# Routing on an un-normed x, and expert chunks requested during the attention, in a two-block transformer kernel

### What does this kernel compute?

```python
def rms_norm(x, g):
    xf = x.astype(jnp.float32)
    y = xf * lax.rsqrt(jnp.mean(xf * xf, axis=-1, keepdims=True) + EPS)
    return (y * g.astype(jnp.float32)).astype(x.dtype)

def hierarchical_moe(h, w_rg, b_rg, w_re, b_re, w_gate, w_up, w_down):
    ...
    g_prob = jax.nn.softmax((hf @ w_rg + b_rg).astype(jnp.float32), axis=-1)
    g_sel = jnp.argmax(g_prob, axis=-1)
    g_w = jnp.take_along_axis(g_prob, g_sel[:, None], axis=-1)
    e_logits = (hf @ w_re + b_re).astype(jnp.float32).reshape(-1, N_GROUPS, EXPERTS_PER_GROUP)
    e_in_group = jnp.take_along_axis(e_logits, g_sel[:, None, None], axis=1)[:, 0]
    top_p, top_i = lax.top_k(jax.nn.softmax(e_in_group, axis=-1), TOP_K)
    ...
    for grp in range(N_GROUPS):
        sl = slice(grp * EXPERTS_PER_GROUP, (grp + 1) * EXPERTS_PER_GROUP)
        hid = jax.nn.silu(jnp.einsum('td,edf->tef', hf, w_gate[sl])) * jnp.einsum('td,edf->tef', hf, w_up[sl])
        y = y + jnp.einsum('tef,efd->td', hid * combine[:, sl, None].astype(hid.dtype), w_down[sl])
    return y.reshape(b, s, d)

def first_block(x, p, ...):
        h = rms_norm(x, mix_norm_g[i])
        z = h @ w_in[i]
        ...
        merged = jax.nn.sigmoid(gate_r) * y_r + jax.nn.sigmoid(gate_s) * y_s
        x = x + merged @ w_out[i]
        x = x + hierarchical_moe(rms_norm(x, ffn_norm_g[i]), w_router_group[i], b_router_group[i],
                                 w_router_expert[i], b_router_expert[i], w_exp_gate[i],
                                 w_exp_up[i], w_exp_down[i])
        ple = rms_norm(p[i] @ w_ple[i], ple_norm_g[i])
        x = x + jax.nn.sigmoid(rms_norm(x, ple_gate_norm_g[i]) @ w_ple_gate[i]) * ple
```

### What does the change do?

The router and the gather work on x times the gain; the inverse root, one number for each token, is applied to the logits (L1999's place) and in the copy of the turned tokens. The logits are plain float32 products with the tokens on the partitions, so the split of the normed x, the router's weight split and the turn of the logits go. The parts of h of the first block lie compactly in half of HX, so that chunk 5 and, with the modulation input moved in A, chunk 1 are requested before the attention, chunks 4 and 0 and two of the fourth experts' pairs in the merge and at its end. The last block of the output weights is requested ahead of chunk 0. The 13 modulation steps that stood beside tiles of the branch outputs (10) and of the output projection (3) stand beside gate tiles. Three of the four embedding products are moved behind the rank product, and the copy of token rows behind the second gather.

```diff
+ALOFT = (1, 5)
...
+    plan.tile("logits", "dve")
     plan.tile("n_ffn", "act")
-    plan.block("w_router", t["w_r"], KD, 36)
-    plan.tile("router", "act")
-    plan.chunk("w_router", 0, KD, 0, 36, ("tile", len(plan.tiles)), len(plan.tiles))
-    plan.tile("logits", "dve")
...
+        HX_A = HX[:, 0, :, :].rearrange("p k n -> p (k n)").rearrange("p (a k n) -> p a k n", a=2, k=KD)
...
-        SG = cut(10240, 4, 512)
+        SG, SG_A = cut(10240, 4, 512), cut(12288, 4, S)
...
-        LT = A[0:36, 8960:8960 + S]
-        SC = cut(14336, 2, D)
+        WR, ROOTS = JUNK[:, 512:512 + KD * 36].rearrange("p (k n) -> p k n", k=KD), SM[:, 260:260 + ST]
+        SC = cut(10240, 2, D)
...
-            return (A[:, 10240:16384], ring[:, :, :].rearrange("p a n -> p (a n)"), HXW[:, 0:6 * CHUNK], SCR[:, :]
+            return (A[:, 10240:16384], ring[:, :, :].rearrange("p a n -> p (a n)"), HXW[:, 2 * CHUNK:8 * CHUNK], SCR[:, :]
...
-            return (LC[:, :], HXW[:, 6 * CHUNK:8 * CHUNK], BR[:, 0:2 * CHUNK])[m % OW]
+            return (LC[:, :], HXW[:, 0:2 * CHUNK], BR[:, 0:2 * CHUNK])[m % OW]
...
-            sp.dma_start(A[:, 14336:14336 + 2 * D], t["c_rows"]).then_inc(loaded_c, 16)
+            sp.dma_start(A[:, 10240:10240 + 2 * D], t["c_rows"]).then_inc(loaded_c, 16)
...
+            for n in range(RING, plan.n_before_moe):
+                if n == plan.block_at["w_Agate000"] + RING:
+                    for m in ALOFT:
+                        load_expert_part(m)
+                load_block(n)
+                if n == plan.block_at["w_Aout2"]:
+                    sp.wait_ge(tile_ready, plan.tile_at["Agate113"] + 1)
+                    load_expert_part(4)
+                    load_fourth(1)
+                if n == plan.block_at["w_Aout6"]:
+                    sp.wait_ge(mod_used, MOD_EARLY)
+                    sp.dma_start(WR, t["w_r"].rearrange("(k p) n -> p k n", p=P)).then_inc(router_loaded, 16)
+                    sp.wait_ge(merged, KD)
+                    load_expert_part(0)
                     load_fourth(0)
-                if n == NW - 1:
-                    load_fourth(1)
-                    sp.wait_ge(ple_ready, 4)
-                    load_fourth(2)
+                if n == 2 * RING:
+                    sp.dma_start(X[:, :, S:2 * S], t["ctxT"].rearrange("(k p) n -> p k n", p=P)).then_inc(loaded_ctx, 16)
+
+            for n in (2, 3):
+                for m in range(n - 2, n):
+                    wait_used([x for x in range(plan.n_before_moe) if x % RING == m][-1])
+                load_expert_part(n)
+            sp.wait_ge(tile_ready, plan.tile_at["Aout7"] + 1)
+            for n in (6, 7):
+                load_expert_part(n)
+            sp.wait_ge(ple_ready, 4)
+            load_fourth(2)
+            for n in range(NW, EXPERT_CHUNKS):
+                wait_expert_used(sp, n - NW)
+                load_expert_part(n)
             n0 = plan.n_before_moe
             for n in range(n0, plan.block_at["w_B0gv0"]):
                 if n < n0 + RING:
...
+            def route_products():
+
+                pe.wait_ge(router_loaded, 16)
+                logits, sums = open_tile("logits"), open_tile("n_ffn")
+
+                def logit(k):
+                    pe.wait_ge(gained, k + 1)
+                    for j in range(ST):
+                        mm = pe.matmul(logits[:, 36 * j:36 * j + 36], NS2[:, k, S + j * P:S + j * P + P], WR[:, k, :],
+                                       start=(k == 0 and j == 0), stop=(k == KD - 1), skip_group_check=True)
+                    return mm
+
+                def token_sums(k):
+                    for j in range(ST):
+                        mm = pe.matmul(sums[:, j:j + 1], NS2[:, k, j * P:j * P + P], ONES[:, 0:1],
+                                       start=(k == 0 and j == 0), stop=(k > 0), skip_group_check=True)
+                    return mm
+                for k in range(KD - 1):
+                    logit(k)
+                c["summed"] += 1
+                pe.wait_ge(summed, c["summed"])
+                token_sums(0)
+                logit(KD - 1).then_inc(tile_ready, 1)
+                c["squares"] += KD
+                pe.wait_ge(squares, c["squares"])
+                token_sums(KD - 1).then_inc(tile_ready, 1)
...
-            norm_tail("n_ffn", ns(S, NS2), S)
-            h_ready(1)
+            route_products()
...
-                if v >= 2:
-                    pe.wait_ge(h_copied, v - 1)
+                pe.wait_ge(h_copied, (v + 2) % 4 + 1)
                 for i in range(2):
                     for k in range(2):
...
                 mm.then_inc(rows_ready, 1)
+            def turn_tokens(i):
+
+                j, half = i // 2, i % 2
+                for d in range(4 * half, 4 * half + 4):
+                    mm = pe.transpose(PS[:, 4 + i, (d % 4) * P:(d % 4) * P + P], NS2[:, d, S + j * P:S + j * P + P],
+                                      IDENT)
+                mm.then_inc(h_turned, 1)
+            for i in range(2 * ST):
+                turn_tokens(i)
             pe.wait_ge(ple_loaded, 32)
             embed(0)
-            embed(1)
-            W = split_weights()
...
+            embed(1)
             token_rows(1)
+            embed(2)
+            embed(3)
...
             gather(0, 0)
+            gather(0, 1)
             token_rows(0)
-            gather(0, 1)
...
-            norm("n_ffn", KD, lambda k: X[:, k, 0:S], lambda k: NS2[:, k, 0:S], S, 1.0 / D, lambda k: f"Aout{k}")
+            ln_exp()
+            for k in range(KD):
+                norm_square(k, lambda k: X[:, k, 0:S], lambda k: NS2[:, k, 0:S], lambda k: f"Aout{k}")
+            inverse_root("n_ffn", ROOTS, 1.0 / D, ST).then_inc(rstd, 1)
             def copy_ple(v):
...
-            norm_high(S, where=NS2, behind={2: lambda: copy_ple(0), 4: lambda: copy_ple(1)})
-
...
-                act.activation(HT[:, i // 2, (i % 2) * 512:(i % 2) * 512 + 512], PS[:, 4 + i, :], ACT.Copy
-                               ).then_inc(h_copied, 1)
-
+                act.activation(HT[:, i // 2, (i % 2) * 512:(i % 2) * 512 + 512], PS[:, 4 + i, :],
+                               ACT.Identity, scale=ROOTS[:, i // 2:i // 2 + 1]).then_inc(h_copied, 1)
+
+            act.wait_ge(rstd, 4)
...
             turned(2)
             turned(3)
+            copy_ple(0)
...
+            copy_ple(1)
...
             copy_rows(1)
+            copy_ple(2)
+            copy_ple(3)
             copy_slots(0, 0)
+            copy_slots(0, 1)
             copy_rows(0)
-            copy_slots(0, 1)
...
+                        if L == "A":
+                            modulate_next(0)
...
+                        if L == "A" and hf:
+                            for j in range(4):
+                                split(f"{L}gate{b}{hf}{j}")
+                                if c["mod"][0] < 2 * MOD_EARLY:
+                                    modulate_next(0)
...
-                            if L == "A" and (j % 2 or b and not hf):
-                                modulate_next(0)
...
-                dve.tensor_copy(RX["logits"], bank("logits")[:, 0:36 * ST]).then_inc(freed["dve"], 1)
+                ps = bank("logits")
+                wait_rstd()
+                for i in range(ST):
+                    ins = dve.scalar_tensor_tensor(out=lg[:, i, :], in0=ps[:, 36 * i:36 * i + 36], scalar=ROOTS[:, i:i + 1],
+                                                   in1=ROUTER_BIAS, op0=ALU.mult, op1=ALU.add)
+                ins.then_inc(freed["dve"], 1)
...
-            step(dve.memset(HXW[:, 6 * CHUNK:8 * CHUNK], 0.0))
...
                 dve.nop().then_inc(x_ready, 1)
-                if j < 3:
-                    modulate_next(0)
+                dve.tensor_scalar(NS2[:, j, S:2 * S], X[:, j, 0:S], vec("ffn_g", j), None, ALU.mult
+                                  ).then_inc(gained, 1)
             assert c["mod"][0] == 2 * MOD_EARLY
-            split("n_ffn")
-            norm_split(S, lambda st, k: vec("ffn_g", k), where=NS2)
 
             step(dve.memset(RT[:, 448:544], 0.0))
```

More of the change, by code:

```diff
@@ L406, in program @@
             at += n
+        ROUTER_BIAS = BR[:, K1 + 64 + GROUPS_O + ENOUGH:K1 + 64 + GROUPS_O + ENOUGH + 36]
         PAST = RT[:, 608:608 + 32 * ENOUGH].rearrange("p (j e) -> p j e", j=ENOUGH)
@@ L452, in program @@
             sem("masks_ready"), sem("ranks_ready"), sem("rows_ready"), sem("rows_copied"), sem("overflow_ids_ready"))
+        gained = sem("x_times_gain")
         h_turned, h_copied = sem("h_turned"), sem("h_copied")
@@ L470, in program @@
                                                        sem("embedding_scaled"))
-        loaded_c, logits_copied = sem("loaded_c"), sem("logits_copied")
+        loaded_c, router_loaded = sem("loaded_c"), sem("router_loaded")
         c_again, silu_again, mod_used, mod_step = (sem("c_loaded_again"), sem("silu_c_again"), sem("w_mod_used"),
@@ L677, in _, with load_expert_part @@
                 load_block(n)
```

(65 more changed lines are left out.)

### Where does the old version spend its time?

One profiled execution on the slowest core, in us unless ns is written; L12 is line 12 of the kernel. 1 busy time (PEld: TensorE's weight loads), 2 busy tenths in 40 slices (PEclk: granted clock), 3 DMA queues, 4 the chain that ended last, 5 costly groups with the idle time before them and its releaser, 6 DMA issues.

```text
span 2012.5 us, 29050 instructions
## 1 busy us (share of the span) xinstructions
PE 1896.6 (94%) x11458; PEld 1506.7 (75%) x11458; DVE 1171.6 (58%) x2027; ACT 902.0 (45%) x1552; POOL 104.5 (5%) x156
## 2 busy tenths in 40 slices
PE   7989889888999999999999999999899899999999
PEld 7859854444877654688877888888778558998999
DVE  5657653234722365659886666666743455666665
ACT  5455332113663567732233432232374576445453
POOL 0000012221000000000100000000000000000000
PEclk9979899999999799999999999999999999999999
DMA  9616699999433002046644444555633013544553
GB/s 314 220 37 205 227 377 402 401 403 388 143 131 100 21 1 72 19 151 203 210 142 147 136 146 147 167 198 192 204 100 107 22 42 104 177 161 152 184 189 127
DMA packets 210824, 345.50 MB, mean 172 GB/s; under 512 B 13760, under 2 KB 158400, under 8 KB 209408
## 3 DMA queue, kind: packets, MB, share of 16 engines
q1 hardware_dynamic: 188592, 284.88, 41.0%
q0 software_dynamic: 21952, 57.97, 8.4%
q10 hardware_dynamic: 144, 0.79, 0.1%
HBM read 392.86 MB, written 1.05 MB: 196 GB/s over the span
## 4 chain that ended last, share of the span: by engine, by line
PE 79%; DVE 7%; DMA 6%; ACT 5%; issue 2%; SPq 0%; DVEq 0%; ACTq 0%
PE PS L843 20%; PE PS L844 20%; PE PS L845 20%; PE PS L971 3%; PE PS L1181 3%; DMA ring<-in_w_exp 2%; PE PS L987 2%; DMA HXW<-in_w_exp 2%; PE PS L999 2%; ACT CR L1407 2%; DVE CR L1830 2%; PE PS L977 1%; PE PS L1164 1%; PE PS L1209 1%; DMA A<-in_w_exp 1%
## 5 line engine op out<-in xcount | busy, mean ns | idle before, releaser
L1830 DVE TENSOR_TENSOR CR<-ring,CR 128x1024 fp32r<-128x1024 f32 x328 | 400.3, 1222 | 330.9 <-ACT CR L1407 320.8
L843 PE MATMUL PS<-HX,CR 128*128 128x256 f32 (+1 forms) x1512 | 507.4, 336 | 25.6 <-DVE HX L1879 11.8
L844 PE MATMUL PS<-HX,CR 128*128 128x256 f32 (+1 forms) x1512 | 497.0, 329 | 0.0
L845 PE MATMUL PS<-HX,CR 128*128 128x256 f32 (+1 forms) x1512 | 496.6, 328 | 0.0
L1407 ACT ACTIVATE CR<-ring 128x1024 fp32r<-128x1024 f32 x328 | 344.1, 1051 | 268.8 <-PE PS L845 267.1
L843 PEld LDWEIGHTS PS<-HX,CR 128*128 128x128 f32 x1512 | 291.0, 192 | 59.7 <-issue 34.0
L843 PE MATMUL PS<-AR,CR 128*128 128x256 f32 (+1 forms) x960 | 317.9, 331 | 9.4 <-DVE AR L1942 9.4
L844 PE MATMUL PS<-AR,CR 128*128 128x256 f32 (+1 forms) x960 | 317.0, 330 | 0.0
L845 PE MATMUL PS<-AR,CR 128*128 128x256 f32 (+1 forms) x960 | 316.9, 330 | 0.0
L844 PEld LDWEIGHTS PS<-HX,CR 128*128 128x128 f32 x1512 | 291.2, 193 | 28.5 <-issue 4.6
L845 PEld LDWEIGHTS PS<-HX,CR 128*128 128x128 f32 x1512 | 291.0, 192 | 24.4
(11 more groups left out here) (264 smaller groups left out, 2437.3 us busy)
## 6 DMA issues: line engine op xcount, KB each, us to landing
ring<-in_w_in SPq DMA_DIRECT2D x66, 1024.0 KB, 5.3
ring<-in_ffn_w SPq DMA_DIRECT2D x64, 1024.0 KB, 5.4
LC<-in_w_mod POOLq DMA_DIRECT2D x48, 512.0 KB, 4.0
BR<-in_w_mod POOLq DMA_DIRECT2D x48, 512.0 KB, 3.6
A<-in_w_exp SPq DMA_DIRECT2D x14, 1536.0 KB, 19.2
HXW<-in_w_exp SPq DMA_DIRECT2D x12, 1536.0 KB, 16.3
ring<-in_w_out SPq DMA_DIRECT2D x12, 1024.0 KB, 5.3
ring<-in_w_exp SPq DMA_DIRECT2D x8, 1536.0 KB, 18.3
```

The costliest lines, as they stand in the source:

```text
L843: pe.matmul(bank, wh, xh, start=start, stop=False, skip_group_check=skip)
L844: pe.matmul(bank, wh, xl, start=False, stop=False, skip_group_check=skip)
L845: return pe.matmul(bank, wl, xh, start=False, stop=stop, skip_group_check=skip)
L1830: dve.tensor_tensor(lo, src, hi, ALU.subtract).then_inc(lo_done, 1)
```

### How fast was the old version?

| what | before |
|---|---|
| time, median of 3 | 2011.61 us (2010.39 to 2012.87) |
| the profiled execution | 2014.3 us |
| its span in the trace | 2012.5 us |
| TensorE (PE) busy | 1896.6 us, 94% |
| VectorE (DVE) busy | 1171.6 us, 58% |
| ScalarE (ACT) busy | 902.0 us, 45% |
| mean granted TensorE clock | 0.975 of full speed |
| DMA moved | 345.50 MB, mean 172 GB/s |

### Did it help?

New time over old: 0.9959, so close to no change.

The kernel after takes 2002.89 us (median of six, 2001.53 to 2008.03) against 2011.95 us before: ratio 0.9959, 95% interval 0.9946 to 0.9972, a gain of 9.1 us. The two traces, spans of 1999.5 and 2012.5 us, differ by 13.0 us, because the trace of before is of an execution of 2014.3 us and that of after of one of 2001.67 us; they show where the time moved, and the medians say how much.

What follows compares the result with a forecast made beforehand. Three limits in turn: VectorE in the merge, the routing, then DMA from the first expert product. That product 15 us earlier plus 5 us from early transfers gives 20 us: 2011.6 - 20 = 1991.6, rounded to 1991 us, range 1981 to 2001.

Steps and rivals of the forecast that it cites:

- 7 us in the merge: In the merge, VectorE holds TensorE up; modulation steps moved beside gate tiles should hide, giving 7 us back.
- 8 us in the routing up to the first expert product: After Aout7, two short scalings replace norm, split, router product and turn: about 7 of 8 us go, token rows give 1.
- 5 us from expert weights moved ahead: About 8 MB, some 21 us of transfer, moved ahead of the routing removes the backlog; a part, 5 us, adds.
- 9 us of backlog at the first product: A 1.5 MB chunk alone takes 4.1 us but lands after 13.6 us, so about 9 us of requests stand ahead.
- The rate of the transfers: From the first expert product on, DMA is the limit: share 1.00, 381 GB/s.
- 87 matmuls lost in two stretches of 10 us: From 200 to 210 and 220 to 230 us, about 10 us lost where modulation steps stand beside short output tiles.
- tile by tile: In the routing, small products done tile by tile, part of why about 7 of 8 us go.
- The 1 us for the token rows: Ahead of the first expert product, the moved token rows give 1 us more.
- the late embedding products under VectorE's placing: Embedding products put behind the ranks run on a TensorE that has idled and fit under VectorE's placing.
- The rival for a slower time: Early chunks delay output weights in the same queue and late embeddings hold the gather: 2017 us; slower has chance 0.03.

### Why was the prediction wrong?

The forecast was 1991 us (its sum gives 1991.6), a gain of 20 us, from three terms: 7 us in the merge, 8 us in the routing up to the first expert product, and 5 us from expert weights moved ahead. The kernel took 2002.89 us against 2011.95 us (ratio 0.9959, 0.9946 to 0.9972). The direction was right; the sum was twice too large.

**The main cause of the gain.** The first expert product comes 11.1 us earlier (266.03 against 277.11 us), and the stage of experts, 223.1 against 224.1 us long, follows it. Of the 11.1 us, 6.9 lie between the end of Aout7 and that product, 3.8 in the merge and the output projection, 0.4 ahead of the merge. The 6.9 us come from the shorter routing, and a second trace of the kernel after has them too: from the end of Aout7 to the product 21.7 us pass in both, and 28.6 us before. With a delay put into the routing and the early requests kept, that product came 15.2 us later and the stage ended the same 15.2 us later. In these traces the gain at the end of the stage is 12.0 us; the medians give 9.1, so some 3 us of it belong to the executions that were traced (2014.3 and 2001.67 us).

**The step that failed most: the early requests as a gain of their own.** The forecast took 5 us for them, because 1.5 MB chunks landed 13.6 us after their request, which it read as 9 us of backlog at the first product. That median is of eight chunks from 215 to 345 us. The two requested ahead of the first product and the six behind it, in the kernel before (count, KB each, median us to landing):

```profile
A<-in_w_exp SPq DMA_DIRECT2D x2, 1536.0 KB, 9.2
```

```profile
A<-in_w_exp SPq DMA_DIRECT2D x6, 1536.0 KB, 16.9
```

So it says little of the moment of the first product. By then there was little left to request early: in the kernel before, half of the 8 MB (chunks 0 and 1 and a pair of the fourth experts) had also been requested ahead of the routing, and the last of the eight slots was requested at about 260 us, 17 us ahead of that product. Busy time from the start to the first product, before, after, and with the delay in the routing (start and end us; length, busy us and instructions of PE, PEld, DVE, ACT and POOL; PE clock, DMA share, GB/s):

```profile
0.00:277.11 277.11, 238.79 (x1630) 213.19 (x1634) 179.40 (x365) 132.75 (x261) 10.24 (x22) 0.92 0.62 216
```

```profile
0.00:266.03 266.03, 231.64 (x1640) 208.44 (x1644) 172.81 (x353) 129.00 (x251) 10.23 (x22) 0.95 0.66 230
```

```profile
0.00:281.20 281.20, 234.54 (x1640) 210.95 (x1644) 184.76 (x363) 129.06 (x251) 10.28 (x22) 0.92 0.63 218
```

By these rates the DMA engines had moved an estimated 59.9, 61.2 and 61.3 MB: with the early requests only some 1.3 MB more lie ready, and waiting longer adds nothing. All eight slots are then full, and no further chunk for them can be requested until chunk 0 is used: with the delay, the DMA engines moved nothing from 260 to 270 us (share 0.00). In that run, which has the early requests and a first product at 281.2 us, later than before the change, the stage lasted 223.2 us instead of 224.1: they give 0.9 us alone. Their use is another: with the requests put back late and the rest of the change kept, TensorE waited 5.2 us for a chunk in the first round, the stage ended 6.9 us later, and the kernel took 2008.4 us where the kernel after took 2005.19 us on the same chip. So before the change the routing and the transfers were nearly balanced. The shorter way to the first product alone gains about 5 us at the end of the stage (501.20 to 496.02 us), early requests alone about 1 us, both together 12.0 us. In the medians on that chip, against 2012.35 us before, the shorter way alone gains 4.0 us and both together 7.2 us. Adding the terms was wrong: the later of the two limits counts.

**The rate of the transfers held.** The forecast took DMA to be the limit of the stage at 381 GB/s, and 404 GB/s at a share of 1.03 from 280 to 300 us show the engines full there. The Trainium skill (Perfetto Trace Analysis, Roofline) says that a core alone is bounded by its 16 DMA engines at some 435 GB/s together. The 404 GB/s at a share of 1.03 lie a little under it and agree.

**The merge: 3.8 us, not 7, and not from less waiting.** The forecast counted 87 matmuls lost in two stretches of 10 us and put them down to modulation steps on VectorE that held TensorE up. But TensorE idled only 5.1 us of these 20 us (it was busy for 7.57 and 7.29 us), which is some 44 matmuls by the 86 that fit into 10 us; the rest was lost to a clock of 0.83 and 0.66. Busy time from the first gate product to the end of Aout7, before and after:

```profile
143.40:248.47 105.07, 97.98 (x768) 96.56 (x768) 76.69 (x119) 47.52 (x74) 4.07 (x7) 0.95 0.63 215
```

```profile
142.97:244.29 101.32, 94.04 (x771) 92.74 (x771) 78.53 (x125) 47.22 (x73) 4.07 (x7) 1.00 0.71 241
```

TensorE stood idle for 7.1 us of this stretch before and for 7.3 us after, so the moved steps saved no waiting between these two traces. The whole difference is busy time, 97.98 against 94.04 us for nearly the same products, at a clock of 0.95 and 1.00. In a second trace of the kernel after, the stretch took 102.5 us, 6.1 of them idle, at a clock of 0.97. The 2.4 us wait that the old places cost ahead of 205 us is gone, but eight of the 13 steps now stand behind the splits of the two branches and hold up the splits that follow. The chain of waits of the kernel after from 150 us:

```profile
151.23 1.13 DVE JUNK L2160
...
153.66 0.42 DVE AR L1971
154.08 1.13 DVE JUNK L2160
...
155.22 1.14 DVE CR L1851
156.36 0.34 DVE AR L1971
156.70 1.14 DVE JUNK L2160
```

Between the steps (L2160) stand the splits of a branch (L1971) and of weights (L1851), for which TensorE waits, once 1.5 and once 1.7 us: it runs 55 matmuls from 150 to 160 us and ran 81 before. With the steps put back in their old places and all else as after, it ran 81 there again, and the kernel took 2005.53 us against 2005.19 us, so the time shows nothing of their place. In that run the same busy 7.57 us from 200 to 210 us held 64 matmuls at a clock of 1.00, against 51 at 0.83 before. Why the clock was higher is not shown.

**The routing: 6.9 us for 8.** Two scalings, 0.43 us together, stand in the place of the norm, split and turn, as foreseen. But the 28 small logit products of the first seven tiles were not done tile by tile: they stand behind Aout7 in the program, and run there for 3.05 us (L1055 x28). So 5.5 us pass from the end of Aout7 to the routing, where 10.9 us passed before. The 1 us for the token rows did not come, as they still stand ahead of the first product (0.89 us). What came instead is in the gather: its 32 products took 3.57 us, at a clock of 1.00 from 260 to 270 us, where the first 16 alone had taken 3.59 us before. TensorE did the late embedding products under VectorE's placing, as forecast, but for the last 0.5 us: they end at 261.57 us (L1133), and the last step of the placing ends at 261.07 us:

```profile
260.72 0.35 DVE L2119 SCALAR_TENSOR_TENSOR A<-BR,SM,A 128x128 f32<-128x128 f32 x1
```

**The rival for a slower time.** Of the late embeddings holding the gather these 0.5 us are what the trace shows. Early chunks that delay the output weights do not show: with the requests put back late, the merge and the output projection took 101.3 us, as in the first trace of the kernel after.

### What carries over to other kernels?

Before adding gains of earlier compute and earlier transfers that meet at one point, ask which of the two comes last there and by how much: the terms do not add, and each may gain little without the other (5 and 1 us at the end of the stage here, 12 together). A latency from request to landing measured over a stretch with a standing queue is no backlog at the start of it; look at what has landed by the meeting point and count the free slots. Before putting lost matmuls down to a wait, count the idle time and the clock apart. Products that are meant to hide beside earlier tiles must also stand between these tiles in the program.

### What did the runs show of the hardware?

TensorE's granted clock after the same wait was not the same in two executions of the same kernel. In both, TensorE waits 2.5 us for a merged part, up to 219.61 us in the first and 217.53 us in the second. Busy time from 218 to 224 us, first and second trace of the kernel after:

```profile
218.00:224.00 6.00, 3.75 (x29) 3.55 (x30) 4.81 (x12) 3.17 (x4) 1.43 (x2) 1.00 1.06 368
```

```profile
218.00:224.00 6.00, 5.75 (x27) 5.46 (x27) 4.04 (x9) 3.85 (x5) 1.43 (x2) 0.50 1.15 337
```

In the first the clock stays at 1.00 (2.4 GHz); in the second it is at 0.50 (1.2 GHz), and 5.75 us of work hold 27 matmuls where 3.75 us held 29. That a wait of TensorE for data can put its clock back to the lower level, so that the next work starts cold, is what the Trainium skill says (TensorE: Matmul & The Clock Gate, HAM oscillation — how this bites in real kernels). The second trace agrees, and the first shows that the same wait need not. A forecast that counts matmuls in one trace therefore holds a term that another execution of the same code may not have.
